# Two-layer hybrid transformer with a routed expert block: expert results copied and stored later in a round, first dispatch in plain fp32, last combine reordered

**Trace summary.** How to read it: one execution, slowest core, us unless ns; L and a number is a source line. 1 busy time by engine, 2 the same in 40 slices (tenths; PEclk the granted TensorE clock), 3 DMA queues, 4 the chain that set the end, 5 groups by cost and what they waited for, 6 DMA issues and landing times.

```text
span 1910.4 us, 27241 instructions
## 1 busy us (share of the span) xinstructions
PE 1860.0 (97%) x10612; PEld 1632.1 (85%) x10612; DVE 1433.0 (75%) x1102; ACT 1126.1 (59%) x898; POOL 113.8 (6%) x140
## 2 busy tenths in 40 slices
PE   7999999999999999999899999999999999999996
PEld 7999999899979999997788888888888888888785
DVE  4785665665556865764698898988989889888888
ACT  4544444433335444452677777777777777777774
POOL 3000000000000000000393000000000000000200
PEclk9999999999989999999799999999999999999999
DMA  9856665456555465653499999999999999999993
GB/s 265 270 182 206 226 225 166 147 191 213 178 157 168 133 205 190 201 176 121 170 372 403 389 383 372 389 366 379 371 377 388 364 385 384 364 389 362 388 397 146
DMA packets 289411, 532.90 MB, mean 279 GB/s; under 512 B 25768, under 2 KB 110168, under 8 KB 289328
## 3 DMA queue, kind: packets, MB, share of 16 engines
q1 hardware_dynamic: 282416, 509.64, 75.3%
q0 software_dynamic: 4352, 14.02, 2.2%
q10 hardware_dynamic: 2560, 8.06, 1.1%
HBM read 516.09 MB, written 15.60 MB: 278 GB/s over the span
## 4 chain that ended last, share of the span: by engine, by line
PE 91%; DVE 3%; ACT 2%; DMA 1%; issue 1%; PEld 0%; ACTq 0%; SPq 0%; PEldq 0%; DVEq 0%
PE bank L1696 29%; PE bank L1698 28%; PE bank L1697 28%; DVE w_lo L1519 1%; PE bank L2087 1%; ACT w_hi L1047 1%; DMA raw_more<-w_e_gu 1%; PE bank L1954 1%; PE bank L1929 1%; PE bank L1773 1%; DMA raw<-w_in 0%; PE bank L1818 0%; PE bank L2035 0%; PE bank L2120 0%; PE bank L1864 0%
## 5 line engine op out<-in xcount | busy, mean ns | idle before, releaser
L1519 DVE TENSOR_TENSOR w_lo<-raw,w_hi 128x2048 fp32r<-128x2048 f32 x288 | 651.6, 2289 | 90.9 <-ACT w_hi L1047 90.5
L1047 ACT ACTIVATE w_hi<-raw 128x2048 fp32r<-128x2048 f32 x288 | 550.0, 1916 | 90.6 <-PE bank L1698 83.3
L1143 DVE TENSOR_TENSOR w_lo<-raw,w_hi 128x2048 fp32r<-128x2048 f32 (+1 forms) x141 | 320.8, 2276 | 296.5 <-ACT w_hi L852 295.4
L852 ACT ACTIVATE w_hi<-raw 128x2048 fp32r<-128x2048 f32 (+1 forms) x141 | 268.2, 1904 | 439.1 <-PE bank L1698 419.4
L1696 PE MATMUL bank<-w_hi,xe_hi 128*128 128x512 f32 x896 | 354.6, 396 | 6.5 <-DVE w_lo L1519 5.5
L1698 PE MATMUL bank<-w_hi,xe_lo 128*128 128x512 f32 x896 | 349.9, 390 | 0.0
L1697 PE MATMUL bank<-w_lo,xe_hi 128*128 128x512 f32 x896 | 349.6, 390 | 0.0
L1696 PE MATMUL bank<-xT_hi,w_hi 128*128 128x256 f32 x1200 | 344.7, 287 | 2.0 <-DVE xT_lo L1160 1.8
L1697 PE MATMUL bank<-xT_lo,w_hi 128*128 128x256 f32 x1200 | 341.3, 284 | 0.0
L1698 PE MATMUL bank<-xT_hi,w_lo 128*128 128x256 f32 x1200 | 341.2, 284 | 0.0
L1696 PEld LDWEIGHTS bank<-xT_hi,w_hi 128*128 128x128 f32 x1200 | 232.1, 193 | 5.9 <-issue 4.9
(11 more groups left out here) (362 smaller groups left out, 2280.7 us busy)
## 6 DMA issues: line engine op xcount, KB each, us to landing
raw<-w_e_gu SPq DMA_DIRECT2D x192, 1024.0 KB, 7.7
raw<-w_e_d SPq DMA_DIRECT2D x96, 1024.0 KB, 7.0
raw<-w_in SPq DMA_DIRECT2D x50, 1024.0 KB, 5.1
raw_more<-w_e_gu SPq DMA_DIRECT2D x32, 1024.0 KB, 7.7
raw<-w_ff_gu SPq DMA_DIRECT2D x22, 1024.0 KB, 5.0
raw<-w_xkv SPq DMA_DIRECT2D x16, 1024.0 KB, 5.4
raw_more<-w_e_d SPq DMA_DIRECT2D x16, 1024.0 KB, 7.2
raw<-w_ff_d SPq DMA_DIRECT2D x11, 1024.0 KB, 4.7
```

The costliest lines, as they stand in the source:

```text
L852: act.activation(w_hi[:, u % SPLIT, 0:f], raw[:, u % RAW, 0:f], ACT.Copy).then_inc(hi_ready, 1)
L1047: act.activation(w_hi[:, u % SPLIT, :], place, ACT.Copy).then_inc(hi_ready, 1)
L1143: dve.tensor_tensor(w_lo[:, u % SPLIT, 0:f], raw[:, u % RAW, 0:f], w_hi[:, u % SPLIT, 0:f].bitcast(F32), ALU.subtract).then_inc(lo_ready, 1)
L1519: dve.tensor_tensor(w_lo[:, u % SPLIT, :], expert_raw(i)[1], w_hi[:, u % SPLIT, :].bitcast(F32), ALU.subtract).then_inc(lo_ready, 1)
```

**Timings so far.**

| | us |
|---|---|
| kernel, median of 3 (lowest to highest) | 1914.91 (1913.27 to 1915.03) |
| the profiled execution's own time | 1912.37 |
| its span | 1910.4 |
| TensorE matmul busy | 1860.0 (97%) |
| VectorE busy | 1433.0 (75%) |
| ScalarE busy | 1126.1 (59%) |
| TensorE waiting for `w_lo` of VectorE, from 800 us on (8 times, longest 0.7) | 5.5 |
| ScalarE waiting for a weight DMA, 933 to 1893 us (3 times, longest 1.9) | 3.0 |
| mean granted TensorE clock over the span | 0.989 of full |

**Reference program.**

```python
def moe_swiglu(x, w_router, b_router, w_gu, w_d):
    logits = xt @ w_router + b_router
    top_logit, top_e = lax.top_k(logits, TOP_K)          # 2 of 8
    top_w = jax.nn.softmax(top_logit, axis=-1)
    ...                                                  # rows gathered by expert, blocks of 128
    def expert_block(args):
        xe, e = args
        g, u = jnp.split(xe @ w_gu[e], 2, axis=-1)       # 1024 x 7168
        return (jax.nn.silu(g) * u) @ w_d[e]             # 3584 x 1024
    yb = lax.map(expert_block, (xb, blk_e)).reshape(n_rows, D)
    return jnp.zeros_like(xt).at[row_tok].add(yb * row_w[:, None])

x = layer_norm(alpha * x + h, ln3_g[l], ln3_b[l])
```

**Modification.** In each of the seven looped rounds ScalarE copies the result of the round before from PSUM behind its third rounding instead of its second, and sends it to DRAM behind the fourth. The first dispatch takes `x` in plain fp32 in 16 matmuls instead of its two fp32r parts in 32; the high part of the dispatched rows is made by ScalarE and the rest by VectorE out of the same banks. In the last combine the four matmuls with the high parts come first, then the four with the rests, by halves instead of by tiles.

```diff
                 if prev is not None:
-                    round_to(2)
+                    round_to(3)
                     act.wait_ge(unit_done, rounds(prev, E_UNITS, E_UNITS, U0))
                     for i in range(2):
                         act.activation(ye[:, 512 * i:512 * i + 512], bank[6 + i][:, :], ACT.Copy).then_inc(drained[6 + i], 1)
+                    round_to(4)
                     for b in (6, 7):
                         act.wait_ge(drained[b], ...)
                     act.dma_start(result_rows[bass.ds(prev * P, P), :], ye[:, :]).then_inc(y_sent, 16)
...
-            for i in range(TT):
-                act.wait_ge(x_gained, i + 1)
-                act.activation(xtok_hi[:, i, :], x[:, i, :], ACT.Copy).then_inc(xtok_hi_ready, 1)
             act.wait_ge(top_ready, 1)
             act.activation(wts[:, :, 1], wts[:, :, 1], ACT.Exp).then_inc(exp_top, 1)
+            act.wait_ge(x_gained, TT)
...
             act.wait_ge(step_done, route.step_no["dispatch"] + 1)
             for i in range(2):
-                act.activation(xe_hi[:, 4 * i:4 * i + 4, :], bank[i][:, :], ACT.Copy).then_inc(drained[i], 1)
+                act.activation(xe_hi[:, 4 * i:4 * i + 4, :], bank[i][:, :], ACT.Copy).then_inc(xe_hi_ready, 1)
...
-            def token_rest(i):
-                dve.wait_ge(xtok_hi_ready, i + 1)
-                dve.tensor_tensor(xtok_lo[:, i, :], x[:, i, :], xtok_hi[:, i, :].bitcast(F32), ALU.subtract)\
-                   .then_inc(xtok_ready, 1)
-            token_rest(0)
...
             make_sel(0)
-            token_rest(1)
             rest_units(None, 0, 1)
...
             dve.wait_ge(step_done, route.step_no["dispatch"] + 1)
             for i in range(2):
-                dve.tensor_copy(xe_lo[:, 4 * i:4 * i + 4, :], bank[2 + i][:, :].rearrange("p (k s) -> p k s", k=4))\
-                   .then_inc(drained[2 + i], 1)
+                dve.wait_ge(xe_hi_ready, i + 1)
+                dve.tensor_tensor(xe_lo[:, 4 * i:4 * i + 4, :], bank[i][:, :].rearrange("p (k s) -> p k s", k=4),
+                                  xe_hi[:, 4 * i:4 * i + 4, :].bitcast(F32), ALU.subtract).then_inc(drained[i], 1)
...
-                for part, src in enumerate((xtok_hi, xtok_lo)):
-                    for k in range(KD):
-                        dst = bank[2 * part + k // 4][:, P * (k % 4):P * (k % 4) + P]
-                        for i in range(TT):
-                            ...
-                            last = pe.matmul(dst, src[:, i, P * k:P * k + P], sel[:, i, :], start=(i == 0), stop=(i == TT - 1))
+            pe.wait_ge(x_gained, TT)
+            for k in range(KD):
+                dst = bank[k // 4][:, P * (k % 4):P * (k % 4) + P]
+                for i in range(TT):
+                    last = pe.matmul(dst, x[:, i, P * k:P * k + P], sel[:, i, :].bitcast(F32), start=(i == 0), stop=(i == TT - 1))
+            last.then_inc(step_done, 1)
...
-            pe.wait_ge(last_y, 2)
-            for i in range(4):
-                combine(i, i).then_inc(last_sum, 1)
+            for part, (src, ready) in enumerate(((ye_hi, last_y_hi), (ye_lo, last_y))):
+                for half in range(2):
+                    pe.wait_ge(ready, half + 1)
+                    cols = slice(512 * half, 512 * half + 512)
+                    for tile in range(TT):
+                        last = pe.matmul(bank[2 * tile + half][:, :], selT[:, tile, :], src[:, cols], start=(part == 0),
+                                         stop=(part == 1))
+                        if part:
+                            last.then_inc(last_sum, 1)
```

More of the change, by code:

```diff
@@ L239, in hybrid_layers @@
     route.step("ranks", banks=[5])
-    route.step("dispatch", 4, banks=[0, 1, 2, 3])
+    route.step("dispatch", 2, banks=[0, 1])
     route.step("counts", banks=[5])
@@ L313, in hybrid_layers @@
         fprod = at("fprod", [P, 2, 512], F32, A0 + 48 * KIB)
-        xtok_hi = at("xtok_hi", [P, TT, D], F32R, A0)
-        xtok_lo = at("xtok_lo", [P, TT, D], F32R, A0 + 8 * KIB)
         xe_hi = at("xe_hi", [P, KD, P], F32R, A0 + 16 * KIB)
@@ L477, in hybrid_layers @@
         y_added = sem("y_added")
-        xtok_hi_ready = sem("xtok_hi_ready")
         x_gained = sem("x_gained")
-        xtok_ready = sem("xtok_ready")
         rounds_done = sem("rounds_done")
@@ L820, in _ @@
             pool.wait_ge(acc_ready, 1)
-            pool.wait_ge(xtok_ready, TT)
             pool.wait_ge(step_done, route.step_no["dispatch"] + 1)
@@ L1620, in expert @@
                 for i in range(2):
-                    dve.wait_ge(xe_hi_ready, rounds(prev, 2, 2, i + 1))
+                    dve.wait_ge(xe_hi_ready, rounds(prev, 2, 2, 2 + i + 1))
                     dve.tensor_tensor(xe_lo[:, 4 * i:4 * i + 4, :], bank[i][:, :].rearrange("p (k s) -> p k s", k=4),
@@ L1657, in _ @@
             for i in range(4):
-                tile, h = divmod(i, 2)
+                h, tile = divmod(i, 2)
                 dve.wait_ge(last_sum, i + 1)
                 dst = acc[:, tile, 512 * h:512 * h + 512]
-                dve.scalar_tensor_tensor(out=dst, in0=bank[i][:, :], scalar=wlast[:, tile:tile + 1], in1=dst,
+                dve.scalar_tensor_tensor(out=dst, in0=bank[2 * tile + h][:, :], scalar=wlast[:, tile:tile + 1], in1=dst,
                                          op0=ALU.mult, op1=ALU.add).then_inc(acc_done, 1)
@@ L1664, in _ @@
                     dve.wait_ge(acc_done, i)
-                    dve.bn_stats(stats[:, (i - 1) // 2, (i - 1) % 2, :], last)
+                    dve.bn_stats(stats[:, (i - 1) % 2, (i - 1) // 2, :], last)
                 last = dst
@@ L2025, in _ @@
             pe.matmul(bank[b][:, E:2 * E], ones[:, :], picked[:, 0, :], start=False, stop=True).then_inc(step_done, 1)
-            def dispatch(opening=False):
-                for part, src in enumerate((xtok_hi, xtok_lo)):
-                    for k in range(KD):
-                        dst = bank[2 * part + k // 4][:, P * (k % 4):P * (k % 4) + P]
-                        for i in range(TT):
-                            if opening and k == 0:
-                                pe.wait_ge(xtok_ready if part else xtok_hi_ready, i + 1)
-                            last = pe.matmul(dst, src[:, i, P * k:P * k + P], sel[:, i, :], start=(i == 0), stop=(i == TT - 1))
-                last.then_inc(step_done, 1)
             for b, n in route.bank["dispatch"]:
@@ L2040, in _ @@
             pe.wait_ge(sel_ready, 1)
-            dispatch(opening=True)
+            pe.wait_ge(x_gained, TT)
[4 more added lines that the diff above has]
+            last.then_inc(step_done, 1)
             b, n = route.bank["counts"][0]
@@ L2046, in _ @@
             pe.matmul(bank[b][:, 0:E], ones[:, :], picked[:, 1, :], start=False, stop=True).then_inc(step_done, 1)
[L2048 to L2053, removed]
             def expert(prev):
```

**Predicted.** The prediction took TensorE to bound the expert rounds, busy 118.28 of 119 us of one. Seam 6.5, dispatch 2.3 and tail 0.7 sum to 9.5 us saved, so 1905.4 us, range 1901.5 to 1910.5.

**After the run.**

| | before | after |
|---|---|---|
| kernel, median (lowest to highest), 5 runs each | 1914.91 (1913.06 to 1915.05) | 1905.82 (1903.30 to 1907.27) |
| the profiled execution's own time | 1912.37 | 1903.30 |
| its span | 1910.4 | 1901.5 |

What follows compares the result with a forecast made beforehand.

Steps and rivals of the forecast that it cites:

- Seam: Between expert rounds: the third rounding's chain is 1.8 us shorter, TensorE's stall goes; seven times 0.9 gives 6.5 us.
- Dispatch: First dispatch: 16 of 32 matmuls go, 3.4 us less; first expert matmul near 929.6 instead of 932.5 us; 2.3 us counted.
- Clock: Start of the experts: earlier start worth 2.8 us if the clock rises as long after it, half if at the old time.
- Tail: Last combine: no 2.87 us wait for both rests, so VectorE's first sum comes about 0.7 us sooner.
- Weight supply: Expert rounds: if 380 GB/s were the most DMA gives, rounds stay as long, only some 3 us remain, 1912 us.
- The way to a slower kernel: Send moves the seam stall one unit later, +2.5 us; clock rises later after dispatch, +1.5 us: 1918 us; slower, chance 0.03.

**Why the prediction held in time and seam, and missed the dispatch.**

The kernel went from 1914.91 to 1905.82 us; forecast were 1905.4 us, in a range of 1901.5 to 1910.5. **The main cause is the seam between expert rounds**, where ScalarE copied the old result and sent it off, 1.8 us in all, before it rounded the third weight unit, and TensorE then stood still for 0.7 us, seven times. With the copies one rounding later and the send two that wait is gone and a round takes 118.73 us instead of 119.73. With this move made alone, dispatch and tail as before, the kernel took 1908.55 us against 1914.56 on the same chip.

- *Seam, forecast 6.5 us (seven times 0.9).* The mechanism held. The measured size is 6.04 us over six seams, so 1.0 and not 0.9 a seam. The forecast that the copies would push the fourth rounding by 0.3 us was too high: it was 0.06 us.
- *Dispatch, forecast 2.3 us. This step failed*, and its words "the change of type costs nothing" are the place. The forecast was that 16 plain fp32 matmuls would take half the time of the 32 fp32r ones, 3.4 us less, because plain fp32 transposes of the same width kept the same pace, 16 in 3.30 us. But a transpose is one record in the trace and a plain fp32 matmul is two: the 16 matmuls left 32 records in 6.20 us, where the two fp32r parts had been 32 records in 7.1 us. Even these 0.9 us are not a matter of type: at the low clock both kinds of record took 0.21 us, and the new dispatch is shorter because the clock rose at 928.1 us, within it. The trace of before could have told, since a single plain fp32 matmul of 8 columns behind the old dispatch had left two records. VectorE's rests behind ScalarE's copies gave 0.45 us back, near the 0.6 forecast. The first expert matmul came 0.41 us earlier and not 2.9. With the dispatch changed alone the kernel took 1913.47 us against 1914.56, a difference whose interval reaches from 3.3 us faster to 0.4 us slower, and the first expert matmul came 0.8 us earlier. With a dispatch of 16 fp32r matmuls, which leaves the rest of `x` out, the expert started 2.97 us earlier, the size that had been forecast. So the number of records was mis-sized and the path behind it was right. The Trainium skill ("FP8 and Floating Point Precision", TensorE Precision Notes) says that true FP32 takes four passes through the array. This trace shows a factor of two: two records for one call, each as long as an fp32r record of that width. Four passes cannot be read from it.
- *Clock.* The forecast took 2.3 us, between 2.8 us for a clock that rises as long after the start as before and half of that for one that rises at the old time. In the measured pair the low clock lasted 3.3 us into the expert before and 3.5 us after, so it cost the small gain little. With the 16 fp32r matmuls it lasted 5.3 us, and of the 2.97 us won at the start 2.05 were left at the transposes late in the first round.
- *Tail, forecast 0.7 us.* Measured 0.63 us: the first sum comes 3.41 instead of 4.04 us behind the last expert matmul. This compares with one of the two shortest old tails: in six kernels with the old tail the sum came 4.04 to 4.54 us behind. In four of the six, where it was 4.38 to 4.54 us, the granted clock was at 0.50 in most of the combine, after TensorE had waited about 3 us. After the change TensorE waited 1.5 us and the clock stayed at 1.00 through the combine. The new tail was not run alone.
- *Weight supply, the reason given for less.* The DMA share of 1.02 was not a limit: the same share stands at 383 GB/s in a round without one pause of TensorE. ScalarE's waits for weights stayed at 3.2 us (3.0 before). All of these waits fall in the last round, where the supply does reach TensorE: 0.7 us before and 0.3 after, and up to 1.6 us in the other kernels.
- *The way to a slower kernel*, a stall moved one unit on by the send, did not come: the send is issued 0.28 us into the fourth rounding and delays nothing. With copies and send both behind the third rounding the fourth started 0.89 us late, and a round took 118.84 us, 0.11 more than after the change.

The total was hit closer than its parts, and that was luck: the dispatch gave 0.3 us in this pair, and 0.5 where it was changed alone, instead of 2.3, and in its place stand 0.5 us more from the seams and, in the two profiled executions, 0.75 us from in front of the change and 0.4 us more from the last round. The 0.75 us cannot be the change's, since the code there is the same. The 0.4 us follow TensorE's waits for late weights in the last round; whether the change has a part in these is not shown. The last round, in which the results are gathered, varied between 119.70 and 121.83 us; with the same seam code it took 119.70 us in one kernel and 120.50 us in another, where these waits were 0.3 and 1.0 us.

The change did more at the seam than it had to. With the send alone moved behind the fourth rounding and the copies left in place the kernel took 1907.74 us, and a round 118.92 us: 0.8 of the 1.0 us. With copies and send together one rounding later a round took 118.84 us, 0.9 of it. The delay was 1.8 us and the slack about 1.0 us (after the change the third unit's rest is ready 0.99 us before TensorE begins the unit), and either move brings it near or under the slack.

**What to carry to other kernels.**

Where an engine feeds the bottleneck through a short ring of buffers, the work that it does in between is nearly free up to its slack (here at most 0.2 us a round) and delays the bottleneck above it. Read the slack from the trace, as the time from a buffer being ready to its first use where nothing stalls (here about 1.0 us), before deciding what to move, and move the piece that brings the sum under it. Price a matmul by a row of the same kind of matmul, type and mode included, and compare the records in the trace with the calls in the source; a transpose is no witness for a product. Small steps such as the dispatch and the tail are read from marks inside the trace, since the whole kernel's times scatter by up to 5.6 us. Even these marks want several executions: a step of 0.5 us was smaller than the 0.9 us by which the same code differed.

**What the runs showed of the hardware.**

**Plain fp32 against fp32r.** A plain fp32 matmul of 128 columns leaves two records, an fp32r one leaves one, and a record costs the same 0.21 us at the low clock in both. So at this width two fp32r products (high and rest) cost TensorE what one plain fp32 product does. What plain fp32 saved here was the splitting of `x` on ScalarE and VectorE, and the marks show no gain from that: from the last layer norm to the selection it was 18.65 us before and 18.77 after. The Trainium skill ("TensorE: Matmul & The Clock Gate", Terms) says that trn2's transpose mode is four times faster for FP32; in this trace the transposes, 128 columns wide and at the low clock, take one record of 0.21 us against two for a product, a factor of two, and for this case the measurement decides.

**The clock behind and within the dispatch.** In all five kernels with an fp32r dispatch (before; the seam alone; copies and send behind the third rounding; the send alone; 16 matmuls) the granted clock stayed at 0.50, 1.2 GHz, through the whole dispatch, though TensorE was busy without a pause for up to 7 us, and rose only 3.3 to 5.5 us into the expert matmuls. In both kernels with the plain fp32 dispatch it rose to 1.00 within the dispatch. After the whole change it fell again once TensorE had waited 1.8 us for the rests:

```profile
923.00:928.00 5.00, 4.87 (x23) 4.90 (x24) 2.48 (x4) 0.00 (x0) 0.00 (x0) 0.50 0.35 103
928.00:929.00 1.00, 1.00 (x10) 1.00 (x10) 0.00 (x0) 0.00 (x0) 0.00 (x0) 0.93 1.04 401
929.00:931.00 2.00, 0.68 (x7) 0.58 (x6) 0.94 (x2) 1.09 (x2) 0.00 (x0) 1.00 0.20 75
931.00:932.00 1.00, 0.54 (x2) 0.48 (x3) 1.00 (x2) 0.00 (x0) 0.00 (x0) 0.78 0.00 0
932.00:935.00 3.00, 3.00 (x9) 2.32 (x8) 3.00 (x2) 0.00 (x0) 0.00 (x0) 0.50 0.11 15
```

With the dispatch changed alone it stayed at 1.00 over the same wait. Why the two differ, and why fp32r dispatches never raised the clock, was not tried; one execution of each is no proof of a rule. The old tail was as divided: TensorE's wait of about 3 us ahead of the combine brought a fall in four kernels and none in two. What it cost can be read from kernels with the same code up to there: from the selection to the first round's transposes it was 112.64 and 112.80 us where the low clock went 3.3 and 3.7 us into the expert, and 113.58 us in both where it went 5.3 and 5.5 us. That 0.9 us is as much as one whole seam, and a part of the scatter of the times.
